# Hybrid decoder step with a 32-expert MoE on one Trainium2 core: the norm of x applied behind the projections, the output projection turned round

## The edit

The raw rows of x are transposed as they land, the first four blocks of columns before the projections and the other four between them. The parts are made of raw x times the gain. The rms is made later, turned into a row of per-token factors on every partition by a product of ones with a diagonal (`rms_b`), and multiplied in behind the projections: once for v, squared for the C gate (for C and h together), once on the convolution's output for B. The columns of w_in come in the order v, C, h, B instead of C, h, v, B. The output projection has w_out as stationary and z as moving operand, and lands x transposed; the raw transposed x kept in `x_raw` is added, the sum goes straight into the router's products, and its squares are summed by a product with ones in the same bank. The token rows of the new x are made by transposes behind the logits, the second half of the columns after the first. The last of the first four ring units is now loaded behind these transposes. The final gain is loaded later.

The diff, cut to its core:

```diff
-        x_t = flat_h[:, 0:KD * T].rearrange("p (k n) -> p k n", k=KD)
...
+        x_raw = flat_n[:, 0:KD * T].rearrange("p (k n) -> p k n", k=KD)
+        c_gate = flat_x[:, 0:KC * T].rearrange("p (k n) -> p k n", k=KC)
+        p_t = flat_x[:, KC * T:2 * KC * T].rearrange("p (k n) -> p k n", k=NG)
...
+        rms_b = gain[:, 0:T]
+        rms_sq = gain[:, T:2 * T]
+        diag = gain[:, 2 * T:2 * T + NTILE * P].rearrange("p (t n) -> p t n", t=NTILE)
+        x1_at = KD * D + KC * CL + NG * 2 * T
+        x1_t = w2_flat[:, x1_at:x1_at + KD * T].rearrange("p (k n) -> p k n", k=KD)
+        x1_sq = flat_h[:, 0:KD * T].rearrange("p (k n) -> p k n", k=KD)
...
-        OUT_BLOCKS = [(k, n) for k in range(KC, KD) for n in range(YN)] + [(k, n) for n in range(YN) for k in range(KC)]
+        HIGH, LOW = slice(0, T), slice(T, 2 * T)
+
+        OUT_BLOCKS = [(k, n) for ks in (range(KC, KD), range(KC)) for n in range(YN) for k in ks]
...
+        IN_COLUMNS = (3, 1, 2, 0)
+        IN_BANKS = (4, 0, 4, 0)
+
+        def mix_bank(m):
+
+            return (m + KC) % KD
...
-            for j, col in enumerate((1, 2, 3, 0)):
+            for j, col in enumerate(IN_COLUMNS):
                 w_in_cols = w_in[0][:, col * DC:(col + 1) * DC].rearrange("(k p) n -> p k n", p=P)
                 if j == 0:
-                    nc.sync.dma_start(w_in_sb[:, j, 0:4], w_in_cols[:, 0:4]).then_inc(w_in_begun, 16)
+                    nc.sync.dma_start(w_in_sb[:, j, 0:2], w_in_cols[:, 0:2]).then_inc(w_in_begun, 16)
+                    nc.sync.dma_start(w_in_sb[:, j, 2:4], w_in_cols[:, 2:4]).then_inc(w_in_second, 16)
...
-            nc.sync.dma_start(gain[:], final_norm_g[None, :].to_broadcast([P, D])).then_inc(consts_landed, 16)
...
-            sp.wait_ge(z_conv_made, 1)
-            load_w1(0, 3, 1, 3)
             sp.wait_ge(w_mix_used, IN_BLOCKS + KD)
-            load_w1(0, 3, 0, 3)
             load_w1(0, 2, 1, 2)
             sp.wait_ge(w_mix_used, IN_BLOCKS + 2 * KD)
             load_w1(0, 2, 0, 2)
+            sp.wait_ge(z_conv_made, 1)
+            sp.wait_ge(x1_turned, 2 * NTILE)
+            for e in range(2):
+                load_w1(0, 3, e, 3)
...
-            pe.wait_ge(scaled, NTILE)
-            pe.wait_ge(front_t_read, 1)
-            for k in range(KD):
-                for t in range(NTILE):
-                    last = nc.tensor.transpose(psum[:, k, t * P:t * P + rows[t]],
-                                               x_norm[0:rows[t], t, k * P:(k + 1) * P],
-                                               ident[0:rows[t], 0:rows[t]])
-                last.then_inc(x_t_ready, 1)
...
+            def turn_x(k, t):
+
+                return nc.tensor.transpose(psum[:, k % 4, t * P:t * P + rows[t]],
+                                           x_acc[0:rows[t], t, k * P:(k + 1) * P],
+                                           ident[0:rows[t], 0:rows[t]])
+
+            keep_awake(8, ident[:])
+            for t in (2, 0, 1):
+                pe.wait_ge(x_landed[t], 16)
+                for k in range(4):
+                    last = turn_x(k, t)
+                    if t == 1:
+                        last.then_inc(x_t_ready, 1)
...
                     if j == 0 and k == 0:
-                        pe.wait_ge(x_low_ready, 4)
-                    elif j == 0 and k >= 4:
+                        pe.wait_ge(x_low_ready, 1)
+                    elif j == 0:
+                        if k == 2:
+                            for q in range(4, KD):
+                                pe.wait_ge(x_raw_ready, q - 3)
+                                for t in range(NTILE):
+                                    last = turn_x(q, t)
+                                last.then_inc(x_t_ready, 1)
...
+                    if j == 1 and k == 2:
+
+                        pe.wait_ge(diag_ready, 1)
+                        for t in range(NTILE):
+                            last = mm(psum[:, 4 + t, T:T + rows[t]], ones[0:rows[t], :], diag[0:rows[t], t, 0:rows[t]],
+                                      start=True, stop=True, skip_group_check=True)
+                        last.then_inc(rms_b_made, 1)
...
             for i, (k, n) in enumerate(OUT_BLOCKS):
+                if i == 4:
+                    pe.wait_ge(z_conv_made, 1)
                 if i == KD:
                     pe.wait_ge(z_conv_low_ready, 1)
                 pe.wait_ge(w_low_ready, IN_BLOCKS + i + 1)
-                w_h = w_high[:, (IN_BLOCKS + i) % 3, :]
-                w_l = w_out_low[:, k, n * BANK:(n + 1) * BANK]
-                first, final = k == 4, k == 3
-                for t in MIX_ORDER:
-                    if i == 0 and t == MIX_ORDER[2]:
-                        pe.wait_ge(z_conv_made, 1)
-                    z = z_pool_parts[:, k - KC] if k >= KC else z_conv_parts[:, k]
-                    z_h = z[:, t * P:t * P + rows[t]]
-                    bank = psum[:, mix_bank(t, n), :]
-                    if t == 2:
-
-                        mm(bank[0:2 * NS], z[:, NP:T + NS], w_h, start=first, stop=final, skip_group_check=True)
-                        last = mm(bank[0:NS], z_h, w_l, start=False, stop=final, skip_group_check=True)
-                    else:
-                        z_l = z[:, T + NS + t * P:T + NS + (t + 1) * P]
-                        mm(bank, z_h, w_h, start=first, stop=False)
-                        mm(bank, z_h, w_l, start=False, stop=False)
-                        last = mm(bank, z_l, w_h, start=False, stop=final)
-                    if final and t != MIX_ORDER[2]:
+                z = z_pool_parts[:, k - KC] if k >= KC else z_conv_parts[:, k]
+                first, final = k == KC, k == KC - 1
+                for m in range(KC):
+                    w_h = w_high[:, (IN_BLOCKS + i) % 3, m * P:(m + 1) * P]
+                    w_l = w_out_low[:, k, n * BANK + m * P:n * BANK + (m + 1) * P]
+                    out = psum[:, mix_bank(KC * n + m), 0:T]
+                    mm(out, w_h, z[:, HIGH], start=first, stop=False)
+                    mm(out, w_h, z[:, LOW], start=False, stop=False)
+                    last = mm(out, w_l, z[:, HIGH], start=False, stop=final)
+                    if final and m < KC - 1:
                         last.then_inc(mixed, 1)
                 last.then_inc(w_mix_used, 1)
...
-            keep_awake(3, ident[:])
-            for k in range(KD):
-                for t in range(NTILE):
-                    if k == 0:
-                        pe.wait_ge(residual, YN * NTILE)
-                    last = nc.tensor.transpose(psum[:, k, t * P:t * P + rows[t]],
-                                               x_acc[0:rows[t], t, k * P:(k + 1) * P],
-                                               ident[0:rows[t], 0:rows[t]])
-                last.then_inc(x_t_ready, 1)
-
-            for k in range(KD):
-                pe.wait_ge(x_t_act if k % 2 else x_t_dve, k // 2 + 1)
-                last = mm(psum[(k % 4) * E:(k % 4 + 1) * E, 0, 0:T], router_g[:, k, :], x_t[:, k, :],
-                          start=(k < 4), stop=(k >= 4))
+            for m in range(KD):
+                pe.wait_ge(x1_ready, max(m + 1, KC))
+                g = m % 3
+                mm(psum[g * E:(g + 1) * E, 7, 0:T], router_g[:, m, :], x1_t[:, m, :], start=(m < 3), stop=(m >= KD - 3),
+                   skip_group_check=True)
+                pe.wait_ge(x1_sq_ready, m + 1)
+                last = mm(psum[3 * E:4 * E, 7, 0:T], ones[:, 0:E], x1_sq[:, m, :], start=(m == 0), stop=(m == KD - 1),
+                          skip_group_check=True)
             last.then_inc(logit_parts_ready, 1)
-            keep_awake(1, x_t[:, 0, :])
+
+            def turn_x1(n, t):
+
+                for q in range(KC):
+                    last = nc.tensor.transpose(psum[0:rows[t], TURNED_BANKS[n][t], q * P:(q + 1) * P],
+                                               x1_t[:, KC * n + q, t * P:t * P + rows[t]], ident[:])
+                last.then_inc(x1_turned, 1)
+
+            turn_x1(0, 0)
             pe.wait_ge(logit_parts_read, 1)
             for t in range(NTILE):
-                last = mm(psum[0:rows[t], 1, t * E:(t + 1) * E], logit_parts[:, t * P:t * P + rows[t]],
-                          pick_table[:, 0:E], start=True, stop=True)
+                last = mm(psum[0:rows[t], 3, 64 * t:64 * t + E + 1], logit_parts[:, t * P:t * P + rows[t]],
+                          pick_logits[:], start=True, stop=True)
             last.then_inc(logits_ready, 1)
-
-            keep_awake(6, x_t[:, 0, :])
+            turn_x1(0, 1)
+            turn_x1(0, 2)
+            for t in REST_ORDER:
+                turn_x1(1, t)
...
+                            pe.wait_ge(x_norm_ready, NTILE + 1)
+                            pe.wait_ge(x_rest_copied, 1)
...
-            for t in range(NTILE):
-                if t == 1:
-                    continue
-                act.wait_ge(x_landed[t], 16)
-                A(x_norm[0:rows[t], t, :], x_acc[0:rows[t], t, :], ACT.Square,
```

(186 more changed lines are left out.)

294 lines of the change are left out of this document (126 added, 168 removed).

## The computation

```python
def layer(x, ...):
    xn = rmsnorm(x, norm_mix_g)                       # x * rsqrt(mean(x^2) + eps) * g
    proj = xn @ w_in                                  # (tokens, 2048): B gate | C gate | h | v
    u = C * h
    zc = B * dwconv3_causal(u)                        # 3 taps along the tokens
    zp = scale * GroupLinear(trailing_mean_w(v) - v)  # w in (2, 4, 8, 16), 4 groups of 128
    x = x + concat([zc, zp]) @ w_out
    xn = rmsnorm(x, norm_ffn_g)
    logits = xn @ router_w + router_b                 # 32 experts
    vals, idx = top_k(logits, 4); gates = softmax(vals)
    for e in range(32):
        gu = xn @ exp_w1[e] + exp_b1[e]               # 1024 -> 2048
        h = swiglu_clamped(gu)
        x += combine[:, e] * (h @ exp_w2[e] + exp_b2[e])
    return x
# final rmsnorm of x; the last rows of u and v are returned as caches
```

## The kernel as it stood

| | before |
|---|---|
| time, median of 3 runs | 1075.53 us (1074.55 to 1075.86) |
| the profiled execution, its own time | 1075.71 us |
| span in the profile | 1074.0 us |
| PE busy | 1015.5 us (95%) |
| DVE / ACT / POOL busy | 280.0 / 177.5 / 75.2 us |
| DMA | 420.37 MB, mean 391 GB/s |
| chain of waits, by engine | PE 62%, DMA 33% |

### Its profile

One profiled execution on the slowest core, in us unless ns is written; L12 is line 12 of the kernel. 1 busy time (PEld: TensorE's weight loads), 2 busy tenths in 40 slices (PEclk: granted clock), 3 DMA queues, 4 the chain that ended last, 5 costly groups with the idle time before them and its releaser, 6 DMA issues.

```text
span 1074.0 us, 11391 instructions
## 1 busy us (share of the span) xinstructions
PE 1015.5 (95%) x4577; PEld 417.6 (39%) x4577; DVE 280.0 (26%) x507; ACT 177.5 (17%) x375; POOL 75.2 (7%) x66
## 2 busy tenths in 40 slices
PE   9989999999999999999999999999999999999896
PEld 8977543333333333333333333333333333333232
DVE  2585402121213131222222221213122222212123
ACT  5345312101011110201010101001020101010012
POOL 4767000000000000000000000000000000000001
PEclk9999899999999999999999999999999999999989
DMA  9937279999999999999999999999999999999991
GB/s 347 353 142 309 79 284 400 411 426 428 427 429 430 428 429 428 428 427 428 429 430 430 428 430 427 428 427 428 429 430 430 428 430 428 427 427 427 424 417 71
DMA packets 37873, 420.37 MB, mean 391 GB/s; under 512 B 4988, under 2 KB 5536, under 8 KB 12745
## 3 DMA queue, kind: packets, MB, share of 16 engines
q1 hardware_dynamic: 37679, 419.63, 93.2%
q10 hardware_dynamic: 162, 0.32, 0.1%
HBM read 418.62 MB, written 1.49 MB: 391 GB/s over the span
## 4 chain that ended last, share of the span: by engine, by line
PE 62%; DMA 33%; DVE 2%; issue 1%; SPq 1%; ACT 1%; POOL 0%; POOLq 0%; DVEq 0%; ACTq 0%
DMA ring<-in_exp_w 33%; PE psum L697 27%; PE psum L719 13%; PE psum L650 8%; PE psum L668 1%; PE psum L564 1%; PE psum L566 1%; PE psum L565 1%; PE psum L496 1%; PE psum L658 1%; PE psum L741 1%; PE psum L590 1%; PE psum L591 1%; PE psum L592 1%; PE psum L742 1%
## 5 line engine op out<-in xcount | busy, mean ns | idle before, releaser
L697 PE MATMUL psum<-ring,work 128*64 128x512 f32 x2048 | 464.6, 599 | 27.3 <-DMA ring<-in_exp_w 26.4
L697 PEld LDWEIGHTS psum<-ring,work 128*64 128x64 f32 x2048 | 138.0, 137 | 297.3 <-issue 259.1
L719 PE MATMUL psum<-ring,work 128*64 128x512 f32 x1024 | 228.8, 601 | 8.7 <-DMA ring<-in_exp_w 8.1
L719 PEld LDWEIGHTS psum<-ring,work 128*64 128x64 f32 x1024 | 75.9, 138 | 150.2 <-issue 149.3
L1315 DVE TENSOR_TENSOR x_acc<-x_acc,psum 128x512 f32<-128x512 f32 (+1 forms) x90 | 57.5, 678 | 181.1 <-PE psum L742 181.1
L1327 DVE TENSOR_SCALAR work<-psum 128x512 f32<-128x512 f32 x32 | 20.6, 687 | 316.8 <-PE psum L697 316.8
L650 PE MATMUL psum<-x_norm,place 128*128 128x512 f32 x180 | 90.0, 626 | 0.0
L995 ACT ACTIVATE work<-psum 128x512 f32<-128x512 f32 x30 | 17.9, 597 | 390.0 <-PE psum L650 390.0
L1472 POOL TENSOR_TENSOR x_norm<-x_acc,gain 128x512 f32<-128x512 f32 x2 | 2.6, 1276 | 950.6 <-DVE x_acc L1385 950.5
L1345 DVE SCALAR_TENSOR_TENSOR y_low<-psum,gate_of,y_high 128x512 fp32r<-128x512 f32 x32 | 24.0, 751 | 145.1 <-ACT y_high L1020 144.3
L1020 ACT ACTIVATE y_high<-psum,gate_of 128x512 fp32r<-128x512 f32 x32 | 22.0, 688 | 207.9 <-PE psum L719 206.1
(11 more groups left out here) (199 smaller groups left out, 611.6 us busy)
## 6 DMA issues: line engine op xcount, KB each, us to landing
ring<-in_exp_w SPq DMA_DIRECT2D x186, 2048.0 KB, 25.2
ring<-in_exp_w SPq DMA_DIRECT2D x10, 1024.0 KB, 27.2
ring<-in_w_in SPq DMA_DIRECT2D x3, 2048.0 KB, 19.5
ring<-in_w_out SPq DMA_DIRECT2D x1, 4096.0 KB, 13.9
ring<-in_w_in SPq DMA_DIRECT2D x2, 1024.0 KB, 6.4
ring<-in_exp_w SPq DMA_DIRECT2D x4, 512.0 KB, 22.9
x_acc<-in_x_prompt SPq DMA_DIRECT2D x2, 512.0 KB, 3.8
out<-x_norm SPq DMA_DIRECT2D x4, 256.0 KB
```

Source lines behind the costliest of these rows:

```text
L697: last = mm(psum[e * SLOTS:(e + 1) * SLOTS, c, :], gathered_t[:, b, 2 * i + j, e, :], ring_w1[:, slot, e, j, c * BANK:(c + 1) * BANK], sta ...
L719: last = mm(psum[e * SLOTS:(e + 1) * SLOTS, y_bank + c, :], h_t[:, 4 * i + j, e, :], ring_w2[:, slot, e, j, c * BANK:(c + 1) * BANK], star ...
```

## Expected

The prediction took the expert weight stream as the bound, its start set by the front. Savings of 4, 4, 3.5 and 4.5 us made 16, less 2 for the vector engine: 1061.5 us, range 1056 to 1069.

## Measured

New time over old: 0.9958, so close to no change.

The changed kernel takes 1068.79 us (median of 10 runs, 1066.57 to 1071.43) beside 1073.81 us for the kernel before (10 runs, 1070.14 to 1075.86). The ratio is 0.9958, with a 95% interval of 0.9942 to 0.9975: faster by 0.4%, where 1.3% was forecast. 1061.5 us was the forecast, and 1068.8 us lies inside its range near the upper end, but the gain is 5.0 us in the medians instead of 14.

A forecast was written before the change was run, and what follows sets the result against it.

The forecast's parts named there:

- earlier start, with the first eight blocks: First projection product at an estimated 10 us instead of 16.16; first eight blocks then slowed, so 4 us saved, not 6.
- projections from the second on: Projections with v first and pooling under them: about 4 us of stalls go, less 2 us for added vector engine work.
- output projection: Output projection, 28.1 us before: twelve products of 288 columns a block instead of eight of 512, about 24.5 us, saving 3.5.
- behind it, to the first unit's first product: Behind the output projection: 3.0 us of adds and 5.4 of transposes go, squares and rms cost 4 back; 4.5 us saved.
- the first unit's products: First unit's 32 expert products, behind the front: the prediction named no saving or loss here.
- the stream of weights is the bound and the front sets its start: Expert weights behind the front, at 428 GB/s, bound the kernel; what the front saves comes off the end one for one.

## Looking back

### Why the forecast had the way right and the size wrong

**The main cause.** The change made the kernel 5.0 us faster (1073.8 to 1068.8 us), where 14 were forecast. What sets the time is the end of the first unit of expert products, which starts the stream of weights, and it moved by 4.0 us only (137.05 to 133.07 us). Two things that the change brought in took most of the missing gain, and each was shown by taking it away. First, the vector engine's series of work ahead of the C gate (the second projection's result times the squared norm factors), made longer by the norm factors and by the pooling put first, made TensorE wait 3.5 us before the fourth projection and then run four microseconds at a clock of 0.58; with 4.4 us of that series (router weights times gain) moved behind it, the kernel took 1064.8 us. Second, the change took filler products out of TensorE's queue behind the router, and TensorE stood idle for 2 us before the first gather; behind that its clock was 0.66 over ten microseconds, and the first unit's 32 products took 9.13 instead of 7.09 us. With thirteen small products put there the kernel took 1065.3 us, and with both edits 1060.8 us, ratio 0.9884 to the kernel before.

Step by step, in us saved (the measured column is read from the profiles of the two kernels):

| step | forecast | measured |
|---|---|---|
| earlier start, with the first eight blocks | 4 | 0.8 |
| projections from the second on | 2 (4 less 2) | -2.6 |
| output projection | 3.5 | 1.5 |
| behind it, to the first unit's first product | 4.5 | 6.3 |
| the first unit's products | 0 | -2.0 |
| sum, at the end of the first unit | 14 | 4.0 |

That both edits together land at 1060.8 us, beside 1061.5 forecast for the change alone, is in part luck: the first and third rows stay short by 5.2 us together, and the fourth is over by 1.8.

**That the stream of weights is the bound and the front sets its start: right.** The stream keeps 428 GB/s before and after. With the end of the first unit at 137.05, 133.07, 128.17 and 125.34 us in four kernels (before, changed, router weights late, both edits), the medians were 1073.8, 1068.8, 1064.8 and 1060.8 us: 11.7 us at the first unit are 13.0 us in the time (14.0 against the runs of the kernel before that were taken with the last). The other kernels fit less closely: 129.24 us and 1065.3 us with the thirteen products alone, 132.12 and 1068.8 with short squares, 127.61 and 1065.3 with short squares and the router weights late (4 runs). Behind the first unit the profiled executions took between 932.8 and 937.5 us, so a step of 1 or 2 us in the front need not show in the time.

**Start of the projections, an estimated 10 us instead of 16.16, less 2 us for what runs beside them, so 4 us: right in kind, too large at both ends.** The first product came at 11.56 us, 1.6 us later than estimated, behind a wait of 2.4 us for GpSimd's first part. The first eight blocks then took 18.9 us instead of 12.9. I had taken 2 us off for this; it was 6.0, of which 2.2 came back since the states' transposes moved into the same stretch. So the second projection began at 30.5 us instead of 31.26: the early start was worth 0.8 us, not 4. In the 6.0 us are 2.0 us of x transposes, 1.3 us of the states' transposes, waits of 0.7 us for GpSimd's parts, and half clock from 12 to 15.5 us, worth about 1.5 us: in another profile with the same code up to there the clock was 1.00 and the stretch to the eighth block took 15.9 instead of 17.4 us. The vector engine's squares beside the blocks cost about 1.0 us, part of it in those waits: with squares over 16 columns, also at a clock of 1.00, the stretch took 14.9 us. I had none of the clock in the sum.

**About 4 us of stalls should go from the projections, less 2 us for the vector engine: wrong, and the step that cost most.** The pooling's wait of 2.4 us and the 1.3 us for the states did go. In their place came the wait of 3.5 us for the C gate, about 1.5 us of slow clock behind it, and slower second and third projections (+1.4 us, although the kernel before had a clock of 0.51 there from 32 to 35 us). I had put the output projection at 73.6 us (79.62 less 6); it began at 81.46. I had seen that the vector engine has more to do, but looked for it behind the third projection, at the convolution. There it did no harm: it was done at 76.5 us, while the pool products ran to 77.8. The harm was earlier, at the C gate, which frees the banks that the fourth projection needs. Pick tables and router weights had stood ahead of it before as well; the pooling and the norm factors were new there. The vector engine had 34 us of work in series between the end of the states' transposes (28.6 us) and the ready gate (62.6 us), against 28.7 us for the second and third projection. The kernel before would have warned of it: its vector engine was idle for 7.4 us ahead of that place, and the pooling put in front took 13.4 us.

**Output projection 3.5 us shorter: half right.** Fewer columns gave 1.5 us. The 16 blocks took 26.6 us. The forecast took 24.5 us for the blocks, although 0.84 of 28.1 us is 23.7 us. In the timeline one product of 288 columns starts 0.133 us after another, so a block of twelve takes 1.6 us, or 0.46 ns a column; eight products of 512 columns took 1.76 us before, or 0.43 ns a column. Narrower products cost more per column here, and about 1 us of small gaps between them came on top.

**Behind it 4.5 us: right in kind, low.** It was 6.3 us (22.21 to 15.89). The adds and transposes left the chain as said. But about 2 us of this are not theirs: before, the mask of the chosen experts was ready at 122.8 us and its product began at 125.0 us, behind the six fillers, which took 4.75 us, most of them at a clock of 0.53. The change took them out. How much the new rms cost, against the 4 us set aside for it, is not separated.

**The clock: not in the sum at all.** Before, the clock stood at 0.50 to 0.53 from 114 to 124 us, while the router, the choice of experts and the fillers ran, and TensorE's own work was the chain there; at the first unit it was back at 1.00. In the changed kernel it is 1.00 to 120 us, TensorE does 0.03 us of work in the last two of them, and the clock is 0.50 from 122 to 128 us, over the 32 products that nothing hides. So the fillers had a price and a use: without them the mask's product no longer waits, and the first gather and the first unit run slow (2.75 instead of 2.17 us and 9.13 instead of 7.09, against the kernel with thirteen products there). By the Trainium skill, page "TensorE: Matmul & The Clock Gate", section "Part 1: The HAM clock gate", the array runs at 1.2 GHz when it has been idle and at 2.4 GHz when busy; the trace agrees in the two levels, with 0.50 behind the idle time and 1.00 throughout where the gap was filled. Idle time alone does not account for every fall, though: in the kernel before the clock fell at about 114 us, while TensorE was busy with transposes.

**A slowdown that is real and yet not the cause.** Beside the vector engine's squares, two GpSimd parts took 4.19 us; with short squares they took 1.29 us each. By the Trainium skill, page "SBUF — State Buffer", section "Who interferes with whom", VectorE and GpSimd share a port pair, and the later one blocks until the other has ended; the trace agrees for these operations, whose inputs are all in SBUF: of the vector engine's three squares the first took 1.22 us and the others, each begun beside a GpSimd part, 2.31 and 2.29 us. But taking it away moved the median by nothing (1068.83 against 1068.79 us), for the wait for the C gate stayed at 3.5 us.

### What to carry over

When work is taken off one engine's critical path by multiplying it in later on another, sum the receiving engine's whole queue up to each point that hands a buffer back, and put whatever has no early reader (here 4.4 us of router weights) behind that point. A stage that gets shorter, or loses products that seemed useless, also moves the idle times behind which TensorE's clock falls: look at the granted clock in the stage that follows, and fill the gap with small products if unhidden work comes next, as long as they hold up nothing themselves. A local slowdown is worth repair only if the wait that ends last goes with it.

### What was not expected of the hardware

- Thirteen products of 128 x 128 whose result nobody reads, put into idle time, took 3.5 us off the kernel (1068.8 to 1065.3 us); the same 32 products took 7.09 us at a clock of 1.00 and 9.13 us where the clock was 0.66 over the ten microseconds around them.
- The wait of 3.5 us before the fourth projection cost more than its length: without it the output projection began 4.8 us earlier. The clock over the first four microseconds of the fourth projection was 0.58 with the wait; without it, from 62 to 66 us, it was 1.00.
- The clock need not be the same at the same place. From 12 to 16 us, with the same code up to there and an idle time of 2.4 us before the first product, it was 0.57, 0.66 and 0.68 in three profiles and 1.00 in two, worth about 1.5 us.
